# GpSimd makes six of the 24 low parts of an expert's weights, the vector engine the other eighteen

### What does this kernel compute?

```python
def moe(x, router_w, wg, wu, wd):
    ...
    for e in range(N_EXPERTS):        # 8 experts, D_MODEL 1024, D_FF_EXPERT 1408
        out = out + combine[:, e:e + 1].astype(x.dtype) * swiglu(xt, wg[e], wu[e], wd[e])
    ...
def swiglu(x, wg, wu, wd):
    return (jax.nn.silu(x @ wg) * (x @ wu)) @ wd
```

### What was edited?

GpSimd makes the low parts of units 2, 6, 10, 14, 18 and 22 of every expert with the same subtraction, and raises a semaphore of its own; the vector engine leaves those units out. TensorE waits on the one or the other semaphore, by the unit's number. On GpSimd the low parts of a pair of experts stand ahead of the gather of the tokens of the pair after the next.

```diff
+POOL_LOW = tuple(j for j in range(EUNITS) if j % 4 == 2)
+DVE_LOW = tuple(j for j in range(EUNITS) if j % 4 != 2)
...
                 def eunit(j):
-                    pe.wait_ge(elo_ready, EUNITS * v + j + 1)
+                    if j in POOL_LOW:
+                        pe.wait_ge(elo_pool_ready, len(POOL_LOW) * v + POOL_LOW.index(j) + 1)
+                    else:
+                        pe.wait_ge(elo_ready, len(DVE_LOW) * v + DVE_LOW.index(j) + 1)
...
                 vv, jj = (v, j) if j < EUNITS else (v + 1, j - EUNITS)
+                if jj in POOL_LOW:
+                    return
                 dve.wait_ge(ehi_ready, EUNITS * vv + jj + 1)
...
+            def low_parts(v, first=0, last=len(POOL_LOW)):
+
+                for j in POOL_LOW[first:last]:
+                    pool.wait_ge(ehi_ready, EUNITS * v + j + 1)
+                    G.tensor_tensor(elow_of(j % ESLOTS), eraw(j % ESLOTS), ehigh_of(j).bitcast(F32), ALU.subtract)\
+                        .then_inc(elo_pool_ready, 1)
+
             def run_pass(ps, k):
                 for i in range(ps.np):
 
+                    if i == 1:
+                        low_parts(2 * ps.p0, 0, 1)
+                    elif i > 1:
+                        for side in range(2):
+                            low_parts(2 * (ps.p0 + i - 2) + side, 1 if i + side == 2 else 0)
                     pool.wait_ge(idx_ready, 2 * k + (1 if i == 0 else 2))
...
                     pick(k, 2 * i)
+                for i in range(ps.np - 2, ps.np):
+                    for side in range(2):
+                        low_parts(2 * (ps.p0 + i) + side)
```

More of the change, by code:

```diff
@@ L404, in trunk_kernel @@
         elo_ready = sem("expert_weight_lo_ready")
+        elo_pool_ready = sem("expert_weight_lo_by_gpsimd_ready")
         eunit_used = sem("expert_unit_used")
```

### Where does the old version spend its time?

One profiled execution on the slowest core, in us unless ns is written; L12 is line 12 of the kernel. 1 busy time (PEld: TensorE's weight loads), 2 busy tenths in 40 slices (PEclk: granted clock), 3 DMA queues, 4 the chain that ended last, 5 costly groups with the idle time before them and its releaser, 6 DMA issues.

```text
span 1112.3 us, 19584 instructions
## 1 busy us (share of the span) xinstructions
PE 1052.8 (95%) x7494; PEld 987.7 (89%) x7494; DVE 782.1 (70%) x1118; ACT 643.6 (58%) x859; POOL 29.4 (3%) x49
## 2 busy tenths in 40 slices
PE   5999898799999999999999898999999999999994
PEld 4999896599999999998996698989999998989993
DVE  5697643476555566698653535898999998989983
ACT  5767433455443445467533352878768876776861
POOL 0010000000000000000000001000000000000000
PEclk9999999999999999999999995999999999999997
DMA  9555469855655566544579545999989998998961
GB/s 360 164 156 150 147 252 346 332 158 172 188 176 183 176 187 177 176 153 145 156 254 362 213 136 188 358 364 352 392 309 375 364 384 304 377 342 325 355 253 42
DMA packets 65748, 278.27 MB, mean 250 GB/s; under 512 B 7512, under 2 KB 7768, under 8 KB 65024
## 3 DMA queue, kind: packets, MB, share of 16 engines
q1 hardware_dynamic: 62352, 264.33, 67.3%
q0 software_dynamic: 2880, 12.40, 3.2%
q10 hardware_dynamic: 432, 0.38, 0.1%
HBM read 270.03 MB, written 7.06 MB: 249 GB/s over the span
## 4 chain that ended last, share of the span: by engine, by line
PE 72%; DVE 14%; ACT 5%; DMA 5%; issue 3%; SPq 0%; DVEq 0%; ACTq 0%
PE bank L661 9%; PE bank L662 9%; PE bank L663 9%; PE bank L664 7%; PE bank L666 7%; PE bank L665 7%; DVE weight_lo L1548 4%; PE bank L653 3%; PE bank L659 3%; PE bank L658 3%; DMA ring<-dense 3%; DMA ring<-experts 2%; ACT wh L1147 2%; PE bank L691 2%; DVE rstd L1543 1%
## 5 line engine op out<-in xcount | busy, mean ns | idle before, releaser
L1862 DVE TENSOR_TENSOR weight_lo<-ring,wh 128x1408 fp32r<-128x1408 f32 x192 | 306.3, 1620 | 38.0 <-ACT wh L1416 35.2
L1548 DVE TENSOR_TENSOR weight_lo<-ring,wh 128x1024 fp32r<-128x1024 f32 x170 | 205.8, 1223 | 167.1 <-ACT wh L1147 166.6
L1416 ACT ACTIVATE wh<-ring 128x1408 fp32r<-128x1408 f32 x188 | 258.4, 1381 | 59.5 <-PE bank L659 46.3
L1147 ACT ACTIVATE wh<-ring 128x1024 fp32r<-128x1024 f32 x170 | 178.0, 1056 | 151.4 <-PE bank L657 119.6
L661 PE MATMUL bank<-xh,wh 128*128 128x264 f32 x812 | 236.0, 291 | 13.2 <-DVE xl L1563 8.6
L662 PE MATMUL bank<-xl,wh 128*128 128x264 f32 x812 | 231.6, 285 | 0.0
L663 PE MATMUL bank<-xh,weight_lo 128*128 128x264 f32 x812 | 231.3, 285 | 0.0
L661 PEld LDWEIGHTS bank<-xh,wh 128*128 128x128 f32 x812 | 154.0, 190 | 21.2 <-issue 12.0
L665 PE MATMUL bank<-wh,xl 128*128 128x352 f32 (+1 forms) x496 | 167.7, 338 | 0.0
L662 PEld LDWEIGHTS bank<-xl,wh 128*128 128x128 f32 x812 | 154.3, 190 | 0.1
L663 PEld LDWEIGHTS bank<-xh,weight_lo 128*128 128x128 f32 x812 | 153.7, 189 | 0.0
(11 more groups left out here) (279 smaller groups left out, 1726.9 us busy)
## 6 DMA issues: line engine op xcount, KB each, us to landing
ring<-experts SPq DMA_DIRECT2D x192, 704.0 KB, 6.0
ring<-dense SPq DMA_DIRECT2D x234, 512.0 KB, 3.8
o_k<-kv POOLq DMA_DIRECT2D x2, 1024.0 KB, 4.7
o_v<-kv POOLq DMA_DIRECT2D x2, 1024.0 KB, 8.3
x<-xT SPq DMA_DIRECT2D x2, 528.0 KB, 4.9
o_y<-sq SPq DMA_DIRECT2D x4, 264.0 KB, 2.1
gatew<-gate_w POOLq DMA_DIRECT2D x2, 512.0 KB, 8.5
mem<-memT SPq DMA_DIRECT2D x1, 1024.0 KB, 13.3
```

The lines of the kernel that those rows point to most:

```text
L1147: A(high(k), raw(u), ACT.Copy).then_inc(hi_ready, 1)
L1416: A(ehigh_of(jj), eraw(jj % ESLOTS), ACT.Copy).then_inc(ehi_ready, 1)
L1548: V.tensor_tensor(low(u), raw(u), high(k).bitcast(F32), ALU.subtract).then_inc(lo_ready, 1)
L1862: V.tensor_tensor(elow_of(jj % ESLOTS), eraw(jj % ESLOTS), ehigh_of(jj).bitcast(F32), ALU.subtract).then_inc(elo_ready, 1)
```

### What were the times without the change?

| | before |
|---|---|
| time, median of 3 runs | 1118.32 us (1115.23 to 1120.05) |
| profiled execution, its own time | 1113.92 us |
| its span | 1112.3 us |
| TensorE matmul busy | 1052.8 us (95%) |
| vector engine busy | 782.1 us (70%) |
| ScalarE busy | 643.6 us (58%) |
| GpSimd busy | 29.4 us (3%) |

### Did it help?

The edit cost 1.2% of the run time.

| | before | after |
|---|---|---|
| time, median | 1118.11 us (4 runs) | 1132.39 us (4 runs, 1129.33 to 1135.32) |
| ratio | | 1.0124, 95% interval 1.0095 to 1.0153 |
| span of the profiled execution | 1112.3 us | 1127.6 us |
| from the first gather's transposes to the last scatter's matmuls | 407.3 us | 420.2 us |

The last row needs a word. The two layers ahead of the experts are the same code in all kernels here, and yet their end moves by a few microseconds from one execution to the next. So I compare the expert stage by itself: from the first of the transposes that gather tokens (line 994 before, 997 after) to the start of the last matmul that scatters the outputs (line 1007 before, 1010 after). Before it ran from 685.2 to 1092.5 us. The stage takes 12.9 of the 15.3 us by which the span is longer.

What follows compares the result with a forecast made beforehand. TensorE was taken to set the pace, at 50.2 us per expert; vector engine and GpSimd, excluding each other, sum to 52.2 us, 2 us more per expert, 16 in all on 1118 us: 1134 us, range 1115 to 1170.

Steps and rivals of the forecast that it cites:

- The relief lies off the path: Six low parts, 9.7 us per expert, leave the vector engine; at most about 2 us returns over four pairs.
- GpSimd and the vector engine exclude each other: In the expert stage one engine works while the other waits, read from a copy of 1.72 us against 0.20.
- GpSimd needs about 3.3 us: Per low part of 1408 elements on GpSimd: 1.7 us with one input, estimated twice that with two.
- The sum: Per expert: 35.9 us vector engine plus 19.8 GpSimd, less 3.5 overlap, is 52.2 us; 2 us more, 16 in all.
- A GpSimd unit that is late: A GpSimd unit waiting behind a run of vector operations could stall TensorE beyond the sum; no size given.
- The way to no loss: Subtraction near the copy's rate, 1.7 to 2.2 us, delay hidden; time stays 1118 us; chance of within 0.5%: 0.33.

### Why was the prediction right, and where its sum was not?

The main cause: while GpSimd subtracts, the vector engine's low parts, operations with two inputs in SBUF (the on-chip memory of all engines), stand still, so that GpSimd's help comes back as lost time (75.3 of the 77.8 us that it took over) and as late results. With GpSimd making the same kind of subtraction for nobody, TensorE waiting for none of it, the kernel was 1.6% slower (ratio 1.0159, 95% interval 1.0124 to 1.0194) and the stage of the experts 13.7 us longer; the change itself made that stage 12.9 us longer. With GpSimd just as slow and awaited, but only writing, the vector engine's low parts took 1624 ns instead of 2143 and the loss was about half (ratio 1.0062, 1.0037 to 1.0087). That half is the second cause: a low part that is there 3.5 us after its high part comes too late for TensorE in some places. The causes overlap; neither can be given a share of its own.

Point by point:

- *The relief lies off the path, because TensorE has only 0.46 us of idle time per pair of experts.* Right. With six of 24 low parts taken away and nothing put in their place the vector engine was busy for 66.5 us less, and the ratio was 1.0007 (0.9983 to 1.0030).
- *GpSimd and the vector engine exclude each other, read from a copy of 12 elements that took 1.72 us instead of 0.20 and from a vector operation that took 0.84 instead of 0.50.* Right. All 47 low parts that the vector engine began beside a subtraction of GpSimd ended 1.48 to 1.49 us after that subtraction did, so nearly all of their 1.62 us still lay ahead of them then; beside memsets on GpSimd they took 1.62 us. The Trainium skill, "SBUF — State Buffer", section "Who interferes with whom", says that a vector instruction with two SBUF inputs contends with a GpSimd instruction that reads SBUF, not with one that only writes it, and calls the ports that the two engines share an exclusive lock. The trace agrees on each, as one and the same low part shows: 3.28 us beside the subtraction, 1.62 us beside the memset.
- *GpSimd needs about 3.3 us, twice the 1.7 us of a copy of that length.* Right, though twice 1.7 is 3.4: 3.18 us where the least was in its way, 3.60 us on average. The Trainium skill, "GPSIMD Engine Reference", section "3.1 Elementwise — side-by-side cycle accounting", gives a float32 addition of two inputs of 2048 elements as 1.96 times as long on GpSimd as on the vector engine. The trace agrees for 1408 elements: 3.18 to 1.62 us is 1.96.
- *The sum: 35.9 us of the vector engine and six GpSimd operations of 3.3 us, together 55.7 us, less 3.5 us for what may overlap, is 52.2 us per expert against TensorE's 50.2.* The result fits (104.58 us for a pair, 52.3 per expert), but two of its terms were off and cancel, which is luck. The overlap was larger: one or the other engine was busy for 101.08 us of the pair, 50.5 per expert, 5.2 us below the 55.7 and not 3.5. Its reason holds, for vector operations that read PSUM (where TensorE writes its results) ran beside GpSimd at their usual length (571 ns for one kind of them, and 578 before). And the sum let the two engines never be idle together, but they were for 3.50 us of the pair, 1.75 per expert. So their work taken as one exceeds the 100.40 us that a pair took before by 0.7 us; the rest of the 4.2 us lost per pair is time in which both were idle and results came late. One such place: a low part that took 3.28 us stood in front of the additions that free TensorE's banks, and TensorE stood for 1.49 us. That lateness alone can cost is shown by the run in which GpSimd only wrote: both engines were idle for 58 us of the stage, and it was still 5.9 us longer. For the change itself this division is read from the busy times; no run measured it.
- *A GpSimd unit that is late could stall TensorE beyond the sum.* It did, for 4.6 us of recorded waits, within the sum and not beyond it.
- *The way to no loss: an operation of 1.7 to 2.2 us, its delay hidden by the high parts four units ahead.* Half of that could be tried: writing alone for 1.28 us per unit, GpSimd left TensorE no wait, and the ratio was 0.9971 (0.9947 to 0.9996). And with subtractions of 2.63 us that nobody waited for, the ratio was 0.9990 (0.9968 to 1.0012). The first of these is also the only sign of a gain from the relief, about 2 us of the stage, which is what the idle time of TensorE had allowed; it is a weak one, as the relief with nothing on GpSimd showed none. A subtraction of that length that TensorE waits for was not tried.

What stays open is how far a late result is hidden. Subtractions of 2.63 us that held the vector engine up for 31.1 us in all, 0.65 us each, cost nothing (ratio 0.9990, 0.9968 to 1.0012), and subtractions of 3.72 us that held it up for 83.8 us, 1.75 us each, cost 13.7 us of the stage; no run lies between.

### What carries over to other kernels?

Before work is moved from the vector engine to GpSimd, look in the trace for a place where the two already overlap: an operation that takes much longer there than its twin elsewhere tells whether they can run side by side. Where they exclude each other, time saved on the one comes back on the other (75.3 of 77.8 us here), and then the two have to be reckoned as one engine for such work, and it has to be asked which result becomes late. How much comes back hangs on how long the operation on GpSimd still runs when the vector engine's next one begins, here 1.88 us later in the median: with 3.60 us the vector engine stood still for 1.57 us each time, with 2.63 us for 0.65. Where TensorE idles for 0.5% of a stage, no relief of another engine can give more than that back.

### What did the runs show that I had not expected?

- A two-input subtraction on GpSimd whose inputs and result were one and the same address took 2.63 us and stretched the vector engine's low parts to 1836 ns; with a second input elsewhere and a float32r result it took 3.72 us and stretched them to 2202 ns. In both, a low part held up by it ended 1.48 to 1.49 us after it, so the smaller stretch comes from its shorter time. Which of the two edits made it longer was not tried.
- Not only operations with two tensors stand still, and these others not only beside reads. In the routing, where GpSimd's first subtraction ran for 3.18 us from 678.26 us on, 18 vector operations with one tensor input took 7.34 us together, and 3.71 us in the kernel before. One of them took 3.90 us of that, where the slowest took 0.50 us before. With GpSimd only writing, the slowest of the same line took 4.30 us, so it is not reads alone that hold them up; why was not tried. TensorE was busy with a chain of 11.75 us meanwhile, so this cost nothing that shows. The timeline of the kernel after, the vector engine and GpSimd, and then the answer on that line in the kernel in which GpSimd only writes (fastest, median and slowest in ns):

```profile
676.15 7.34 DVE L1913 TENSOR_SCALAR work<-con,route 128x128 f32<-128x128 f32 x18
...
678.26 3.18 POOL L2151 TENSOR_TENSOR weight_lo<-ring,wh 128x1408 fp32r<-128x1408 f32 x1
...
L1913 DVE TENSOR_SCALAR work<-con,route x24: 266/280/4301, 670.4 to 684.7; 128x128 f32<-128x128 f32 x24
```
